# Cached-key scores of the sampled tokens: the products move from GpSimd to VectorE

## The chip, the cores and the metric

The kernel runs on one core of a Trainium2 chip. The metric is device time in microseconds (us) of one execution. PE is TensorE, DVE is VectorE, ACT is ScalarE, POOL is GpSimd and SP is SyncE, whose queue issues most of the loads.

## The reference, cut to what matters

One step of a two-layer decoder on 512 prompt tokens and 8 sampled tokens. Each sampled token attends to 512 cached keys, which lie in four pages of 128 keys, and to its own new key. There are 8 sub-heads of 64 elements. Everything is f32.

```python
k_past = cache_k[l, page_table].reshape(DB, past, N_SUB, HEAD_DIM)
k_all = jnp.concatenate([k_past, k], axis=1)
s = jnp.einsum('bqhd,bkhd->bhqk', q, k, preferred_element_type=jnp.float32) * (HEAD_DIM ** -0.5)
...
p = jax.nn.softmax(s, axis=-1)
```

After attention and a convolution branch come an output projection and a mixture of 16 experts.

## The kernel before

Both layers run the same program in a loop over `l`. Each engine has its own instruction list, written out by hand, and runs it strictly in order; semaphores join the lists. Tokens go in five tiles in the order `order = [SAMPLE, 0, 1, 2, 3]`; index `i` counts them, so `i = 0` is the tile of sampled tokens.

The stage that the change touches lies between the input projection and the prompt's softmax. For each tile, PE projects q, k and v (`qkv(i)`, 48 matmuls of L653), ACT squares and copies (`squares(i)`, L1114 to L1119), DVE normalizes and rotates (`rows_norm(i)`), PE transposes (`turn_qk(i)`), and ACT writes the keys to memory and copies the transposes out (`keys_out(i)`, L1129 and L1135).

Woven into that are the scores of the eight sampled tokens `b = 0..7` against their cached keys:

1. PE `spread(b)` (L679) copies the query of token `b` to all partitions in bank 7. There is one such bank, so `spread(b)` first waits until `replicate(b - 1)` has emptied the one before (`rep_ok`).
2. ACT `replicate(b)` (L1143) copies bank 7 into one of two halves of `q_rep`. It waits until the product of token `b - 2`, which read that half, is done (`k_used`).
3. POOL multiplies four pages by that query (L1298, 128x2048) into one half of `qk_prod`, which lies in the tile `w_last`, and counts up `k_used`.
4. DVE `score_sums(b)` waits for `k_used` and sums the products over 64 elements in four operations (L1487), one for each page, then counts up `prod_read`, which gives that half back to POOL.

SP loads the next four key pages into the slots that `k_used` frees (L499), then pages of values, and the second half of the output weights into `w_last` once all eight sums are done.

On PE the order is `qkv(i)`, `spread(2i-2)`, `turn_qk(i-1)`, and for `i < 4` `spread(2i-1)`, for `i = 2, 3, 4`; `spread(7)` and `turn_qk(4)` end it. `qkv(4)` waits near its end for `rep_ok` of the sixth copy. The first score matmul of the prompt (L717) waits for the eighth. On DVE the order is

```python
                convolve(2)
                rows_norm(1)
                rows_norm(2)
                score_sums(0)
                score_sums(1)
                convolve(3)
                rows_norm(3)
                score_sums(2)
                score_sums(3)
                rows_norm(4)
                score_sums(4)
                score_sums(5)
```

`convolve(c)` is one channel block of the depthwise convolution: one tensor_scalar (L1437) and 30 scalar_tensor_tensor (L1443), each on 512 elements with a drain behind it. `rows_norm(2)` and those after it wait for the write of an earlier tile's keys (`k_out`), since they overwrite the rows that are being written. After that DVE runs `softmax_a(n)` (masks and maxima, L1545 to L1550) and `softmax_b(n)` (L1557 to L1563) for 16 pairs of a query tile and a head, with the last two sums, 6 and 7, between them.

Of the kernel before, what the change touches and what calls it, by code (L numbers as in the profile page):

```python
# [21 lines left out]
ALU = mybir.AluOpType  # L22
ACT = mybir.ActivationFunctionType
AX = mybir.AxisListType.X
# [5 lines left out]
P = 128  # L30
D = 1024
KC = D // P
SEQ, DEC = 512, 8
# [5 lines left out]
AW = 512  # L39
PAGES = 4  # L40
# [137 lines left out]
def hybrid_step(nc, a, o, x_rows, xn_rows):  # L178
# [17 lines left out]
    with ExitStack() as ctx:  # L196
# [845 lines left out]
        def _(act):  # L1042
# [5 lines left out]
            with act.Fori(0, DEPTH) as l:  # L1048
# [55 lines left out]
                def squares(i):  # L1104
                    t = order[i]
                    n = rows_of[t]
                    act.wait_ge(qkv_ps, l * TILES + i + 1)
                    if i >= 1:
                        act.wait_ge(qsq_read, l * TILES + i)
                    else:  # L1110
                        act.wait_ge(st_ps, l + 1)
                    for j in range(2):
                        for h in range(SUBS):
                            act.activation(qk_sq[0:n, j, h * HD:(h + 1) * HD],  # L1114
                                           bank[2 * (i % 2) + j][rows_at(t, j), h * HD:(h + 1) * HD], ACT.Square,
                                           accum_out=ss[0:n, SUBS * j + h:SUBS * j + h + 1])
                    act.drain()
                    root(rs[0:n, 0:16], ss[0:n, 0:16], 1.0 / HD, n).then_inc(qsq_ok, 1)
                    act.activation(v_rows[0:n, t, :], bank[4][rows_at(t, 2), :], ACT.Copy).then_inc(v_ok, 1)  # L1119
                    act.wait_ge(v_ok, l * TILES + i + 1)  # L1120
                    dst = v_sample[at_l] if t == SAMPLE else v_prompt[at_l][:, t]
                    act.dma_start(dst.rearrange("a p n -> (a p) n"), v_rows[0:n, t, :]).then_inc(v_out, 16)
# [27 lines left out]
                replicate(1)  # L1150
                for i in range(2, TILES):
                    squares(i)
                    replicate(2 * i - 2)
                    keys_out(i - 1)
                    if i < 4:
                        replicate(2 * i - 1)
                replicate(7)
# [124 lines left out]
        @block.gpsimd  # L1282
        def _(pool):

            pool.dma_start(x_rows[0:SEQ, :], a["x_prompt"].rearrange("b s d -> (b s) d")).then_inc(y_add, 16)

            pool.dma_start(x_rows[TOK:TOK + P, :], a["x_prompt"].rearrange("b s d -> (b s) d")[0:P, :])\
                .then_inc(y_add, 16)
            pool.wait_ge(start_in, 48)
            with pool.Fori(0, DEPTH) as l:  # L1290

                with pool.Fori(0, 4) as g:
                    for half in range(2):
                        for j in range(4):
                            pool.wait_ge(page_in[half * 4 + j], l * 128 + g * 16 + 16)
                        pool.wait_ge(rep_ok, l * DEC + g * 2 + (half + 1))
                        pool.wait_ge(prod_read, l * DEC + g * 2 + (half + 1))
                        pool.tensor_tensor(  # L1298
                            qk_prod[:, half, :, :], pages[:, half * 4:half * 4 + 4, :],
                            q_rep[:, half:half + 1, :].to_broadcast([P, PAGES, AW]), ALU.mult)\  # L1300
                            .then_inc(k_used, 1)

                pool.wait_ge(rows_out, l * 160 + 160)
                pool.wait_ge(idx_ok, l + 1)
                pool.sem_inc(pool_tick, 1)

                def gather(e):
                    b = e % 2
                    if e >= 2:
                        pool.wait_ge(xt_ps, l * 2 * UNITS + 2 * (e - 2) + 2)  # L1310
                        pool.sem_inc(pool_tick, 1)
                    pool.indirect_dma_start(out=xe[:, b, :], out_offset=None, in_=xn_rows[:, :],  # L1312
                                            in_offset=bass.IndirectOffsetOnAxis(ap=rows_g[:, e:e + 1], axis=0),
                                            bounds_check=TOK - 1, oob_is_err=False).then_inc(xe_in[b], 16)

                def add_rows(e):
                    b = e % 2
                    pool.wait_ge(y_ok, l * 2 * UNITS + 2 * e + 3)
                    for i, rows in enumerate(halves_of(e)):
                        pool.wait_ge(y_add, adds_before(l, e) + 16 * i)  # L1320
                        pool.sem_inc(pool_tick, 1)
                        n, at = (P, UNITS + 1 + PAIRED.index(e)) if i else (rows.stop, e)
                        pool.indirect_dma_start(out=x_rows[:, :],  # L1323
                                                out_offset=bass.IndirectOffsetOnAxis(ap=rows_g[0:n, at:at + 1], axis=0),
                                                in_=ye[0:n, b, :], in_offset=None, compute_op=ALU.add)\
                            .then_inc(y_add, 16)

                gather(0)
                gather(1)
                gather(2)  # L1330
                for e in range(UNITS):
                    if e + 3 < UNITS:
                        gather(e + 3)
                    add_rows(e)
                pool.wait_ge(y_add, adds_before(l, UNITS))
                pool.wait_ge(spill_ok, l + 1)
                pool.sem_inc(pool_tick, 1)
                n_spill = pool.value_load(sp_i[0:1, 0:1], min_val=0, max_val=MAX_SPILL)
                before = pool.value_load(sp_i[0:1, 1:2], min_val=0, max_val=DEPTH * MAX_SPILL)
                with pool.If(n_spill > 0):  # L1340
                    with pool.Fori(0, n_spill) as i:
                        m = pool.snap(before + i)
                        pool.wait_ge(sp_rows, m + 1)
                        pool.sem_inc(pool_tick, 1)
                        pool.indirect_dma_start(
                            out=xe[:, 0, :], out_offset=None, in_=xn_rows[:, :],
                            in_offset=bass.IndirectOffsetOnAxis(ap=rows_g[:, UNITS:UNITS + 1], axis=0),
                            bounds_check=TOK - 1, oob_is_err=False).then_inc(sp_xe, 16)
                        pool.wait_ge(sp_y, m * 2 + 2)
                        pool.sem_inc(pool_tick, 1)  # L1350
                        pool.indirect_dma_start(
                            out=x_rows[:, :],
                            out_offset=bass.IndirectOffsetOnAxis(ap=rows_g[:, UNITS:UNITS + 1], axis=0),
                            in_=ye[:, 0, :], in_offset=None, compute_op=ALU.add).then_inc(sp_add, 16)
                        pool.wait_ge(sp_add, m * 16 + 16)
                pool.sem_inc(params_go, 1)
                pool.sem_inc(layer_go, 1)
# [3 lines left out]
        def _(v):  # L1361
            def tt(out, in0, in1, op):
                return v.tensor_tensor(out, in0, in1, op)  # L1363
# [24 lines left out]
            with v.Fori(0, DEPTH) as l:  # L1388
# [93 lines left out]

                def score_sums(b):

                    v.wait_ge(k_used, l * DEC + b + 1)
                    for g in range(PAGES):
                        last = v.tensor_reduce(sc_dec[:, g, b * SUBS:(b + 1) * SUBS],  # L1487
                                               qk_prod[:, b % 2, g, :].rearrange("p (h d) -> p h d", d=HD), AX, ALU.add)
                    last.then_inc(prod_read, 1)


# [132 lines left out]

                v.wait_ge(ut_ps, l + 1)
                softmax_a(0)
                softmax_a(1)
                for n in range(16):
                    softmax_b(n)
                    if n + 2 < 16:  # L1630
                        softmax_a(n + 2)
                    if n == 2:
                        score_sums(6)
                    if n == 3:
                        score_sums(7)
                        v.drain().then_inc(dec_in, 1)
                    if n == 6:
                        sampled_max()
                    if n == 7:
                        sampled_combine()  # L1640
                    if n == 8:
                        sampled_weights_out()
                    if n == 12:
                        centre()
                    if n == 14:
                        centre_sampled()
                    if n % 4 == 0 and n >= 4:
                        finish_rows(n // 4 - 1)
# [326 lines left out]
```

## Time and profile before

| what | value |
|---|---|
| median of 3 runs | 1705.57 us (1705.14 to 1705.75) |
| the profiled execution, its own time | 1714.76 us |
| its span from first to last instruction | 1712.8 us |
| PE busy | 1326.1 us, 77% |
| DVE busy | 653.1 us, 38% |
| ACT busy | 237.5 us, 14% |
| POOL busy | 152.3 us, 9% |

Busy shares are averages over stages with different limits. All durations and starts quoted later are from the one profiled execution, in which every time is counted from the start of the span. The 1.96 us between its span and its own time lie around the program.

### The profile page before, as it was taken

The numbers are of one execution on the slowest core, as the hardware profiler recorded it, in microseconds if no ns is written. First come the engines' busy times: TensorE is split into PE (matmuls) and PEld (weight loads), VectorE is DVE, ScalarE is ACT, GpSimd is POOL, SyncE is SP. The second block draws the span as 40 slices with busy tenths as digits, with TensorE's granted clock in tenths as the row PEclk, the third lists the DMA queues.
The fourth block names the chain that finished last, engine by engine and source line by source line (L and its number), as shares of the span: only waits on it lengthen the run. The fifth ranks groups of instructions, "written<-read, shape, count | busy, mean of one in ns | idle before, by whom it ended". The sixth has DMA issues, their size and how long they took to land.

```text
span 1712.8 us, 15348 instructions
## 1 busy us (share of the span) xinstructions
PE 1326.1 (77%) x4582; PEld 629.1 (37%) x4582; DVE 653.1 (38%) x1404; ACT 237.5 (14%) x736; POOL 152.3 (9%) x80
## 2 busy tenths in 40 slices
PE   2989964869659977869749898657895699596895
PEld 1543322335324433424335333233453344242342
DVE  3478668652342010100036777677325410001010
ACT  2011123331100000000020112232211000000000
POOL 0002222000000110101100022300000001101010
PEclk9998985789769998979969898757797799898898
DMA  8601223363246896979383022224812559979692
GB/s 267 227 1 58 73 68 111 104 243 151 95 168 235 310 339 262 343 271 336 75 291 130 1 69 74 70 97 123 319 75 94 208 218 332 350 261 342 257 326 75
DMA packets 102113, 318.96 MB, mean 186 GB/s; under 512 B 10488, under 2 KB 11058, under 8 KB 101932
## 3 DMA queue, kind: packets, MB, share of 16 engines
q1 hardware_dynamic: 84066, 275.49, 43.5%
q0 software_dynamic: 8048, 26.35, 6.5%
q10 hardware_dynamic: 9914, 16.09, 2.7%
q8 instruction: 40, 0.66, 0.2%
q14 instruction: 45, 0.37, 0.1%
HBM read 294.88 MB, written 33.87 MB: 192 GB/s over the span
## 4 chain that ended last, share of the span: by engine, by line
PE 61%; DMA 14%; DVE 9%; ACT 4%; issue 3%; SPq 3%; DVEq 3%; ACTq 1%; POOL 0%; POOLq 0%
PE bank L954 15%; PE bank L653 12%; PE bank L978 8%; PE bank L867 8%; PE bank L622 7%; DMA ring<-in_w_up 6%; DMA x<-in_w_up 5%; PE bank L581 3%; SPq L473 2%; ACT probs L1114 2%; DVE conv L1363 1%; DVE u_t L1363 1%; PE bank L623 1%; PE bank L783 1%; PE bank L738 1%
## 5 line engine op out<-in xcount | busy, mean ns | idle before, releaser
L954 PE MATMUL bank<-ring,probs 128*128 128x512 f32 (+1 forms) x704 | 296.3, 616 | 45.7 <-DMA x<-in_w_up 41.0
L1443 DVE SCALAR_TENSOR_TENSOR conv<-u_t,conv_w,conv 128x512 f32<-128x512 f32 x240 | 203.8, 849 | 44.1 <-issue 39.9
L653 PE MATMUL bank<-ring,feat 128*128 128x512 f32 (+1 forms) x480 | 205.7, 665 | 11.7 <-ACT v_rows L1119 11.7
L1363 DVE TENSOR_TENSOR probs<-bank,vec_g 128x512 f32<-128x512 f32 x52 | 33.7, 687 | 432.0 <-PE bank L581 432.0
L954 PEld LDWEIGHTS bank<-ring,probs 128*128 128x128 f32 (+1 forms) x704 | 112.5, 176 | 180.5 <-issue 180.2
L978 PE MATMUL bank<-ring,v_rows 128*128 128x512 f32 (+1 forms) x352 | 142.8, 599 | 1.5 <-ACT v_rows L1248 1.5
L622 PE MATMUL bank<-feat,ring 128*128 128x512 f32 x256 | 140.1, 641 | 2.2 <-DVE feat L1363 2.2
L653 PEld LDWEIGHTS bank<-ring,feat 128*128 128x128 f32 (+1 forms) x480 | 83.8, 190 | 135.6 <-issue 135.6
L954 PE MATMUL bank<-w_last,probs 128*128 128x512 f32 (+1 forms) x160 | 88.5, 636 | 41.0 <-DMA ring<-in_w_up 40.4
L1298 POOL TENSOR_TENSOR w_last<-x 128x2048 f32<-128x2048 f32 x16 | 74.0, 4647 | 456.9 <-ACT x L1143 305.2
L1323 POOL DMA_INDIRECT x_rows<-qk_t,rows_g x32 | 49.7, 1554 | 592.3 <-DVE qk_t L1870 545.1
L1870 DVE TENSOR_SCALAR qk_t<-bank,gate 128x512 f32<-128x512 f32 x26 | 19.5, 751 | 199.6 <-PE bank L983 199.6
L581 PE MATMUL bank<-const,qk_t 128*128 128x128 f32 (+1 forms) x210 | 34.0, 306 | 69.8 <-DMA probs<-in_conv_w 54.4
L954 PE MATMUL bank<-x,probs 128*128 128x512 f32 (+1 forms) x160 | 85.8, 619 | 0.0
L581 PE MATMUL bank<-const,probs 128*128 128x128 f32 (+1 forms) x152 | 32.8, 345 | 64.4 <-DVE probs L1563 51.7
L978 PEld LDWEIGHTS bank<-ring,v_rows 128*128 128x128 f32 (+1 forms) x352 | 55.0, 173 | 66.4 <-issue 66.0
L867 PE MATMUL bank<-w_last,feat 128*128 128x512 f32 (+1 forms) x160 | 70.1, 629 | 8.9 <-ACT feat L1216 8.9
L623 PEld LDWEIGHTS bank<-feat,ring 128*128 128x128 f32 x256 | 49.1, 192 | 62.2 <-issue 62.2
L1312 POOL DMA_INDIRECT qk_t<-xn_rows,rows_g x26 | 27.0, 1039 | 495.4 <-DVEq L1850 445.4
L978 PE MATMUL bank<-feat,v_rows 128*128 128x512 f32 (+1 forms) x160 | 70.7, 595 | 0.0
L867 PE MATMUL bank<-ring,feat 128*128 128x512 f32 (+1 forms) x160 | 63.9, 595 | 0.0
L1114 ACT ACTIVATE probs<-bank 128x64 f32<-128x64 f32 (+1 forms) x160 | 32.8, 258 | 202.1 <-PE bank L653 156.6
(240 smaller groups left out, 1322.1 us busy)
## 6 DMA issues: line engine op xcount, KB each, us to landing
ring<-in_w_gate SPq DMA_DIRECT2D x22, 2048.0 KB, 15.6
ring<-in_w_up SPq DMA_DIRECT2D x22, 2048.0 KB, 20.9
ring<-in_w_down SPq DMA_DIRECT2D x22, 2048.0 KB, 9.9
ring<-in_w_in SPq DMA_DIRECT2D x10, 2048.0 KB, 17.6
w_last<-in_w_gate SPq DMA_DIRECT2D x10, 2048.0 KB, 15.6
x<-in_w_up SPq DMA_DIRECT2D x10, 2048.0 KB, 21.0
feat<-in_w_down SPq DMA_DIRECT2D x10, 2048.0 KB, 16.6
x<-in_cache_k SPq DMA_DIRECT2D x64, 256.0 KB, 3.0
```

Of the source, the lines that this page charges most:

```text
L581: return pe.transpose(dst, src, ident[0:rows, 0:rows])
L622: pe.matmul(main[:, :], w, feat[:, k, 0:SEQ], start=(k == 0), stop=(k == KC - 1))
L623: mm = pe.matmul(smp, w, feat[:, k, SEQ:TOK], start=(k == 0), stop=(k == KC - 1))
L653: mm = pe.matmul(dst[j][rows_at(t, j), :], feat[:, k, cols(t)], ring[:, 2 + j, k * AW:(k + 1) * AW], start=(k == 0), stop=(k == KC - 1))
L867: mm = pe.matmul(bank[2 * (t % 2) + j][rows_at(t, j), :], feat[:, k, cols(t)], w[:, (k % 4) * D + j * AW:(k % 4) * D + (j + 1) * AW], star ...
L954: mm = pe.matmul(bank[2 + 2 * b + j][rows, :], xe_t[:, b, k, rows], slots[s][:, k * F:(k + 1) * F], start=(k == 0), stop=(k == KC - 1))
L978: mm = pe.matmul(bank[j][rows, :], hid_t[:, b, k, rows], slots[s][:, k * D + j * F:k * D + (j + 1) * F], start=(k == 0), stop=(k == FC - 1))
L1114: act.activation(qk_sq[0:n, j, h * HD:(h + 1) * HD], bank[2 * (i % 2) + j][rows_at(t, j), h * HD:(h + 1) * HD], ACT.Square, accum_out=ss[0 ...
L1298: pool.tensor_tensor(qk_prod[:, half, :, :], pages[:, half * 4:half * 4 + 4, :], q_rep[:, half:half + 1, :].to_broadcast([P, PAGES, AW]), ...
L1323: pool.indirect_dma_start(out=x_rows[:, :], out_offset=bass.IndirectOffsetOnAxis(ap=rows_g[0:n, at:at + 1], axis=0), in_=ye[0:n, b, :], in ...
L1363: return v.tensor_tensor(out, in0, in1, op)
L1443: v.scalar_tensor_tensor(acc, u_t[:, c, bass.ds(w, SEQ)], conv_w[:, c, bass.ds(w, 1)], acc, ALU.mult, ALU.add)
```

## The change

POOL's loop over the products goes. `score_sums(b)` on DVE now waits for the four pages and for the query's copy itself, multiplies, counts up `k_used`, drains, and sums all four pages in one operation. On ACT, `keys_out(i-1)` goes ahead of `replicate(2i-2)`. Sums 6 and 7 move from between the softmax steps 2 and 3 to behind `softmax_a(0)` and `softmax_a(1)`. All other orders stay, those of PE and SP among them.

```diff
                 for i in range(2, TILES):
                     squares(i)
+                    keys_out(i - 1)
                     replicate(2 * i - 2)
-                    keys_out(i - 1)
                     if i < 4:
                         replicate(2 * i - 1)
...
             with pool.Fori(0, DEPTH) as l:
-
-                with pool.Fori(0, 4) as g:
-                    for half in range(2):
-                        for j in range(4):
-                            pool.wait_ge(page_in[half * 4 + j], l * 128 + g * 16 + 16)
-                        pool.wait_ge(rep_ok, l * DEC + g * 2 + (half + 1))
-                        pool.wait_ge(prod_read, l * DEC + g * 2 + (half + 1))
-                        pool.tensor_tensor(
-                            qk_prod[:, half, :, :], pages[:, half * 4:half * 4 + 4, :],
-                            q_rep[:, half:half + 1, :].to_broadcast([P, PAGES, AW]), ALU.mult)\
-                            .then_inc(k_used, 1)
...
                 def score_sums(b):
 
-                    v.wait_ge(k_used, l * DEC + b + 1)
-                    for g in range(PAGES):
-                        last = v.tensor_reduce(sc_dec[:, g, b * SUBS:(b + 1) * SUBS],
-                                               qk_prod[:, b % 2, g, :].rearrange("p (h d) -> p h d", d=HD), AX, ALU.add)
+                    half = b % 2
+                    for j in range(PAGES):
+                        v.wait_ge(page_in[half * PAGES + j], l * 128 + (b // 2) * 16 + 16)
+                    v.wait_ge(rep_ok, l * DEC + b + 1)
+                    tt(qk_prod[:, half, :, :], pages[:, half * PAGES:half * PAGES + PAGES, :],
+                       q_rep[:, half:half + 1, :].to_broadcast([P, PAGES, AW]), ALU.mult).then_inc(k_used, 1)
+                    v.drain()
+                    last = v.tensor_reduce(sc_dec[:, :, b * SUBS:(b + 1) * SUBS],
+                                           qk_prod[:, half, :, :].rearrange("p g (h d) -> p g h d", d=HD), AX, ALU.add)
                     last.then_inc(prod_read, 1)
...
                 softmax_a(0)
+                score_sums(6)
                 softmax_a(1)
+                score_sums(7)
                 for n in range(16):
                     softmax_b(n)
                     if n + 2 < 16:
                         softmax_a(n + 2)
-                    if n == 2:
-                        score_sums(6)
                     if n == 3:
-                        score_sums(7)
                         v.drain().then_inc(dec_in, 1)
```

## Rows read from the trace of the kernel before

**Rows 1.** The page, chain that ended last, shares of the span by engine

```profile
PE 61%; DMA 14%; DVE 9%; ACT 4%; issue 3%; SPq 3%; DVEq 3%; ACTq 1%; POOL 0%; POOLq 0%
```

**Rows 2.** Stage table: length, busy time of PE, PEld, DVE, ACT, POOL, clock, DMA

```profile
112.00:262.00 150.00, 122.02 (x309) 50.68 (x308) 110.27 (x168) 32.23 (x189) 30.54 (x7) 0.85 0.20 60
```

**Rows 3.** Chain in order of time (start, us, what), first layer and one of the second

```profile
186.31 0.61 ACT x L1143
...
217.19 0.61 ACT x L1143
219.91 23.19 PE bank L653 x48
...
248.55 3.93 DMA out_k_prompt<-probs
...
1095.01 4.68 DMA out_k_prompt<-probs
```

**Rows 4.** POOL's instructions in order of time (start, us, what, idle before)

```profile
156.06 9.94 POOL L1298 TENSOR_TENSOR w_last<-x 128x2048 f32<-128x2048 f32 x2 [153.48 <-ACT x L1143]
195.63 9.18 POOL L1298 TENSOR_TENSOR w_last<-x 128x2048 f32<-128x2048 f32 x2 [29.63 <-DVE sc_dec L1487]
```

**Rows 5.** DVE's instructions in order of time, first layer

```profile
133.63 0.55 DVE L1437 TENSOR_SCALAR conv<-u_t,conv_w,vec 128x512 f32<-128x512 f32 x1
...
156.93 4.70 DVE L1443 SCALAR_TENSOR_TENSOR conv<-u_t,conv_w,conv 128x512 f32<-128x512 f32 x1 [0.20 <-issue]
...
166.75 0.75 DVE L1443 SCALAR_TENSOR_TENSOR conv<-u_t,conv_w,conv 128x512 f32<-128x512 f32 x1 [0.20 <-issue]
...
193.02 4.84 DVE L1487 TENSOR_REDUCE sc_dec<-w_last 128x8 f32<-128x512 f32 x8 [0.24 <-issue]
197.95 2.49 DVE L1437 TENSOR_SCALAR conv<-u_t,conv_w,vec 128x512 f32<-128x512 f32 x1
200.80 4.56 DVE L1443 SCALAR_TENSOR_TENSOR conv<-u_t,conv_w,conv 128x512 f32<-128x512 f32 x1 [0.36 <-issue]
...
233.76 0.25 DVE L1452 RECIPROCAL rs<-rs 128x16 f32<-128x16 f32 x1 [0.30 <-issue]
...
238.68 4.83 DVE L1487 TENSOR_REDUCE sc_dec<-w_last 128x8 f32<-128x512 f32 x8 [0.23 <-issue]
...
256.95 4.84 DVE L1487 TENSOR_REDUCE sc_dec<-w_last 128x8 f32<-128x512 f32 x8 [0.23 <-issue]
262.02 0.50 DVE L1363 TENSOR_TENSOR bank<-bank,const 128x128 f32<-128x128 f32 x2 [0.23 <-issue]
...
263.55 0.54 DVE L1550 TENSOR_SCALAR mx<-mx 128x2 f32<-128x2 f32 x1 [0.46 <-issue]
...
265.12 3.42 DVE L1550 TENSOR_SCALAR mx<-mx 128x2 f32<-128x2 f32 x1
268.45 0.15 DVE L1557 RECIPROCAL tmp<-zs 128x2 f32<-128x2 f32 x1
...
270.50 0.17 DVE L1550 TENSOR_SCALAR mx<-mx 128x2 f32<-128x2 f32 x1
```

**Rows 6.** DVE groups by line and shape: busy us, mean ns, idle before

```profile
L1692 DVE TENSOR_SCALAR x<-x,rs 128x1024 f32<-128x1024 f32 x8 | 6.0, 753 | 14.8 <-DMA x_rows<-x 14.8
L1363 DVE TENSOR_TENSOR conv<-conv,probs 128x2080 f32<-128x2080 f32 x2 | 4.7, 2326 | 0.1
L1809 DVE TENSOR_REDUCE conv<-v_rows 128x80 f32<-128x1280 f32 x2 | 3.0, 1486 | 0.1
```

**Rows 7.** Stage table around the third projection; clock is the third number from the end

```profile
157.70:163.70 6.00, 6.00 (x9) 2.65 (x9) 5.80 (x2) 0.60 (x1) 6.00 (x2) 0.54 0.38 110
163.70:181.30 17.60, 17.60 (x42) 7.51 (x41) 10.83 (x17) 0.00 (x0) 2.30 (x1) 1.00 0.38 115
```

**Rows 8.** SP's page issues in order of time, and their landing times

```profile
264.89 8.56 SPq L499 DMA_DIRECT2D x<-in_cache_v  x8
DMA to landing us min/median/max: 2.5/2.9/8.7
```

## The prediction, made before the changed kernel ran

> **What bounds the kernel now.** I read the chain that ended last first: PE holds 61% of the span, DVE 9%, POOL nothing [rows 1]. So POOL's work as such is worth nothing; it counts only through the engines that wait for it. Next the stage table: between 112 and 262 us, where the products lie, PE is busy 122 of 150 us and DVE 110 [rows 2]. In the chain there, the same figure repeats: a projection of 23 us on PE, squares on ACT, a query copy on ACT (L1143), the next projection [rows 3]. The reader is to see that the copy at 217.19 is followed by the projection at 219.91: the copy's partner on PE, `spread`, stands ahead of the projection in PE's list, so a late copy makes PE late. DVE's timeline comes last, for what stands ahead of each sum [rows 5].
>
> **What it removes.** POOL's product holds DVE up. Two run from 156.06 for 9.94 us [rows 4], and the convolution step that starts at 156.93 takes 4.70 us where the same step takes 0.75 at 166.75 [rows 5]; two such steps lose 7.9 us. The pair from 195.63 holds L1437 for 2.49 in place of 0.55 and an L1443 for 4.56 in place of 0.75, 5.75 us together [rows 4, 5]. The last pair meets the first two softmax steps: an idle of 0.46, an L1550 of 0.54 and one of 3.42 where 0.17 is usual, 4.1 us [rows 5]. That is 17.7 us of DVE time in each layer.
>
> **What it adds.** A product of 2048 f32 on DVE. Not in the trace, but 2080 elements, also with one repeated operand, take 2.326 us [rows 6], so 2.29. Bounds: below, the 0.753 of a 1024-element tensor_scalar [rows 6] doubled, 1.5; above, four times the 0.75 of a 512-element operation with two tensors [rows 5], 3.0. I take 2.29, the row of the same operation. The sum over 2048 in one operation: 1280 elements take 1.486 [rows 6], about a ns for each further one, so 2.3, against 4.84 / 2 = 2.42 for four [rows 5]; almost nothing is saved. With the drain, one sum costs 4.6 us from start to start, and the product ends 2.29 after it starts. Eight products are 18.3 us: DVE's total hardly moves. What matters is where they stand.
>
> **The path, first layer.** Before, POOL multiplied ahead, as soon as pages, copy and half were there. Now the product of token b stands behind everything that DVE has in front of `score_sums(b)`.
>
> 1. `score_sums(0)` starts at 193.02 [rows 5]. The product ends at 195.3, and only then may the third copy, `replicate(2)`, run, which ran at 186.31 [rows 3]. `spread(3)` waits for it, and the third prompt tile's projection behind that. PE is 9.1 us late. The swap on ACT puts `keys_out(1)` ahead, so that the key write which `rows_norm(2)` needs is not itself behind that copy; its place against the sums stays the same.
> 2. Two sums end at 202.2, and `convolve(3)` follows. Before, it took from 197.95 to the reciprocal at 233.76, 35.8 us, of which 5.75 was held: 30.1 without [rows 5]. `rows_norm(3)` so starts at 232.4; from its reciprocal to the sums it took 238.68 - 233.76 = 4.92 [rows 5]. `score_sums(2)` starts at 237.3 and its product ends at 239.6. The fifth copy, which ran at 217.19 [rows 3], may run at 239.65. PE is 22.5 us late, the 9.1 included. PE and ACT have nothing else that they may do: `spread(5)` stands ahead of `qkv(4)`, the squares of tile 4 behind `replicate(5)`.
> 3. The fourth product ends at 244.2, in time for the wait inside `qkv(4)`, which needs 23.2 us [rows 3]. DVE now idles until the squares of the last tile. `rows_norm(4)` then waits for the key write, which took 3.93 us and 4.68 in the second layer [rows 3]. Four key pages were being loaded at that time, on the product before; now those have long landed. I take 2.2, about the quickest landing of a page of the same size, 2.5 [rows 8], less what the issue overlaps. That gives back 1.7 and 2.5: late by 20.8.
> 4. Sums 4 and 5 cost 9.2 in place of 4.84 [rows 5], and the eighth copy and its way through PE end within that. The first softmax step starts at 287, against 262.02: late by 25.
> 5. From there to `softmax_b(0)` were 6.43 us, 268.45 - 262.02 [rows 5]; now 6.43 - 4.1 + 9.3 for sums 6 and 7, 11.6. Later 4.84 fall away where these sums stood. Late by 25.4. The softmax steps that had those sums as cover for PE's and ACT's turns may show 0.5 us of waiting: 26.
>
> The second layer has the same times with the longer write: 25.3. Sum 26 + 25.3 = 51.3, rounded to 52 for the copies' handovers. PE, ACT and SP go through the rest of the layer in the same order, so the delay stays: the expert weights are issued behind the pages in SP's list and start late by the same amount.
>
> **What costs nothing, and its cover.** SP's page loads wait for `k_used`. Those for tokens 2 to 5 are issued 30 us and more before use. Those for token 6 are issued after product 4, at 280; four at 8.56 / 8 = 1.07 each and 2.9 to land [rows 8] make 287, and the sum asks for them at 288.3. The cover is 1 us; with a landing of 8.7 [rows 8] it would cost some 4.5 in each layer. The 1.1 us of transposes that ACT now copies ahead of the query lie in ACT's wait for the product. The second half of the output weights is freed by sum 7, now at 298, not needed until the output projection.
>
> **The clock, weighed.** After the short waits of today, a projection's first 6 us run at a granted clock of 0.54, the rest at 1.00 [rows 7]: it starts at 1.2 GHz and rises to 2.4. Longer waits find the same low start already paid for, so I add nothing; if each of the four longer waits brought one more such stretch, half of 6 us each, it would be 12 us [rows 7]. The Trainium skill (TensorE: Matmul & The Clock Gate, "Why this matters for your kernels") advises against idle gaps between bursts of matmuls because the clock falls in them, which speaks against this change; taken by itself that would make the sum 12 higher. The trace agrees with the fall, but has it before the change too.
>
> **Rivals.**
> - *The held-up DVE is the price, and its end shows (faster).* For it: 17.7 us a layer, 4.1 of them on the chain at 265.12 [rows 5]; DVE has 40 us idle in the stage [rows 2], where products could hide. Then 4.1 and 1.7 or 2.5 come back in each layer, some 12 in all, 1693. Against it: product 2 would have to end by 217.19, and `convolve(3)` stands ahead of it until 232. That is the point that decides. Chance 0.02. The Trainium skill (SBUF — State Buffer, "Who interferes with whom") says that a GpSimd operation and a VectorE one with two SBUF inputs shut each other out for the whole instruction; the 4.70 agrees, and by that rule alone the change pays.
> - *The copies do not hold PE up,* because PE could run ahead some other way. What stays is 4.4 for sums 4 and 5 and 0.4 after, less the write: 5 or so for both layers, 1711; slower still, by 0.3%. Near no change it would be if DVE's waits took that as well. Chance 0.03, a third of it within the bound.
> - *More than the forecast:* pages for tokens 6 and 7 land late (9 for both layers), the key write stays slow (4.2), the clock costs as above (12). Any one gives 1762 to 1770. Chance 0.15.
>
> **The numbers.** The forecast has 0.8. The profiled execution took 1714.76, 9 above the median; the delay adds to either, so the median goes to 1705.57 + 52 = 1757.6. Products at the lower bound of 1.5 would take 0.8 off at seven places of each layer's path, 11 in all: 1746. At the upper bound of 3.0 they add 0.7 at the same places, 10 in all: 1768. With the late pages or the clock on top of the forecast 1770, with a little of both 1774. Range 1743 to 1774. 0.2% of the time, about what this measurement can tell from no change, is 3.4 us. Faster 0.02, same 0.02, slower 0.96.
>
> **What would show it.** Right: no POOL product, no DVE step of 4.7 us; two idle times of PE ahead of `spread` in each layer, some 9 us longer and 13 us longer than now; the fifth copy released by DVE's product 22 us later; the key write's wait about 2 us shorter; the stage from 112 us to the first softmax step 25 us longer. Wrong: products far from 2.3 us, a third projection that starts before the first product ends, or a shorter expert stage that gives the delay back.

## The result and the profile after

The changed kernel takes 1762.4 us (median of four runs, 1758.5 to 1763.9) against 1705.7 for the kernel before (1705.1 to 1710.3). The ratio is 1.0323 with a 95% interval of 1.0297 to 1.0348: slower by 56.7 us, where 52 were forecast. The profiled execution took 1761.1 us with a span of 1759.3.

The page, busy time by engine and the chain that ended last by engine:

```profile
PE 1320.3 (75%) x4582; PEld 628.5 (36%) x4582; DVE 652.6 (37%) x1372; ACT 237.5 (14%) x736; POOL 78.3 (4%) x64
...
PE 56%; DMA 14%; DVE 13%; DVEq 4%; ACT 4%; issue 4%; SPq 3%; ACTq 1%; POOL 0%; POOLq 0%
```

DVE is as busy as before (652.6 against 653.1 us), PE nearly so, and POOL has lost 74 us. DVE's figure is a balance, though: its products take 36.6 us, and they stand in place of the hold-ups by POOL, 17.7 us in each layer, which the page of before counts as busy time almost whole. What has changed beside POOL is the chain: DVE's share went from 9% to 13%, PE's from 61% to 56% [rows 1]. No engine is busier; one waits longer.

Which one, PE's timeline shows (start, us, what, and in brackets the idle time ahead and what ended it). L679 is `spread`, L653 the projection behind it:

```profile
158.23 1.59 PE L679 MATMUL bank<-v_rows,const 8*128 8x512 f32 x2 [3.54 <-ACT x L1143]
...
198.89 2.07 PE L679 MATMUL bank<-v_rows,const 8*128 8x512 f32 x2 [13.31 <-ACT x L1143]
200.89 23.66 PE L653 MATMUL bank<-ring,feat 128*128 128x512 f32 x48
...
243.44 2.07 PE L679 MATMUL bank<-v_rows,const 8*128 8x512 f32 x2 [16.82 <-ACT x L1143]
...
284.19 2.07 PE L679 MATMUL bank<-v_rows,const 8*128 8x512 f32 x2 [12.99 <-ACT x L1143]
...
289.79 1.22 PE L717 MATMUL bank<-qk_t 64*128 64x128 f32 x8 [1.63 <-issue]
```

The first `spread` of the stage waits 3.54 us for a query copy; in the kernel before all of them waited 3.5 to 3.6. The three after it wait 13.31, 16.82 and 12.99. The second layer has the same three at 13.32, 17.25 and 13.03. The projection behind the second long wait takes 23.50 us in the chain below, against 23.19 before [rows 3].

DVE's timeline tells what the copies waited for. Products are L1352 from `x` into `w_last`, sums are L1481:

```profile
195.85 2.29 DVE L1352 TENSOR_TENSOR w_last<-x 128x2048 f32<-128x2048 f32 x1 [0.86 <-issue]
198.23 2.29 DVE L1481 TENSOR_REDUCE sc_dec<-w_last 128x32 f32<-128x2048 f32 x1
...
205.19 0.55 DVE L1426 TENSOR_SCALAR conv<-u_t,conv_w,vec 128x512 f32<-128x512 f32 x1
...
235.24 0.25 DVE L1441 RECIPROCAL rs<-rs 128x16 f32<-128x16 f32 x1 [0.30 <-issue]
...
240.41 2.29 DVE L1352 TENSOR_TENSOR w_last<-x 128x2048 f32<-128x2048 f32 x1 [0.48 <-issue]
...
272.97 0.25 DVE L1441 RECIPROCAL rs<-rs 128x16 f32<-128x16 f32 x1 [23.31 <-ACT rs L1045]
276.46 1.29 DVE L1352 TENSOR_TENSOR probs<-bank,rs 128x512 f32<-128x512 f32 x2 [3.24 <-DMA out_k_prompt<-probs]
...
281.16 2.29 DVE L1352 TENSOR_TENSOR w_last<-x 128x2048 f32<-128x2048 f32 x1 [0.48 <-issue]
...
288.49 2.29 DVE L1481 TENSOR_REDUCE sc_dec<-w_last 128x32 f32<-128x2048 f32 x1 [0.47 <-issue]
291.01 0.50 DVE L1352 TENSOR_TENSOR bank<-bank,const 128x128 f32<-128x128 f32 x2 [0.23 <-PE bank L717]
...
292.51 2.29 DVE L1352 TENSOR_TENSOR w_last<-x 128x2048 f32<-128x2048 f32 x1 [0.19 <-issue]
```

Product 0 ends at 198.14, PE's wait at 198.89. Product 2, behind the whole of `convolve(3)`, ends at 242.70, PE's wait at 243.44. Product 4 ends at 283.45, PE's wait at 284.19. Behind sum 3, DVE, which had made PE wait, itself idles for 23.31 us until PE's late projection and ACT's squares have come round. The chain through the same place, in order of time, is this circle:

```profile
240.41 2.30 DVE w_last L1352
243.44 2.07 PE bank L679 x2
245.51 23.50 PE bank L653 x48
...
274.01 2.42 DMA out_k_prompt<-probs
...
281.16 2.29 DVE w_last L1352
...
292.51 2.29 DVE w_last L1352
```

### The profile page after: what moved, and what is told of

The parts are those of the page before. It is cut to its first block, busy times and chain, and to the rows that moved or that the text cites. A ratio compares the mean times of both kernels' runs of the same rounds, so it can differ in the third digit from the quotient of the medians.

```text
span 1759.3 us, 15248 instructions
## 1 busy us (share of the span) xinstructions
PE 1320.3 (75%) x4582; PEld 628.5 (36%) x4582; DVE 652.6 (37%) x1372; ACT 237.5 (14%) x736; POOL 78.3 (4%) x64
## 4 chain that ended last, share of the span: by engine, by line
PE 56%; DMA 14%; DVE 13%; DVEq 4%; ACT 4%; issue 4%; SPq 3%; ACTq 1%; POOL 0%; POOLq 0%
PE bank L954 15%; PE bank L653 9%; PE bank L978 8%; PE bank L867 7%; PE bank L622 7%; DMA ring<-in_w_up 6%; DMA x<-in_w_up 5%; PE bank L581 3%; DVE conv L1432 3%; SPq L473 2%; ACT probs L1114 1%; DVE w_last L1352 1%; DVE conv L1352 1%; DVE u_t L1352 1%; DVEq L1480 1%
## 5 line engine op out<-in xcount | busy, mean ns | idle before, releaser
L653 PE MATMUL bank<-ring,feat 128*128 128x512 f32 (+1 forms) x480 | 204.1, 662 | 11.7 <-ACT v_rows L1119 11.7
L1432 DVE SCALAR_TENSOR_TENSOR conv<-u_t,conv_w,conv 128x512 f32<-128x512 f32 x240 | 180.4, 752 | 44.1 <-issue 39.9
L1352 DVE TENSOR_TENSOR probs<-bank,vec_g 128x512 f32<-128x512 f32 x52 | 33.7, 687 | 431.1 <-PE bank L581 431.1
L653 PEld LDWEIGHTS bank<-ring,feat 128*128 128x128 f32 (+1 forms) x480 | 83.4, 189 | 134.5 <-issue 134.5
L679 PE MATMUL bank<-v_rows,const 8*128 8x512 f32 x32 | 25.0, 872 | 93.8 <-ACT x L1143 93.8
L1301 POOL DMA_INDIRECT qk_t<-xn_rows,rows_g x26 | 27.1, 1041 | 1075.6 <-DVEq L1843 1025.6
```

The source lines that it names most:

```text
L653: mm = pe.matmul(dst[j][rows_at(t, j), :], feat[:, k, cols(t)], ring[:, 2 + j, k * AW:(k + 1) * AW], start=(k == 0), stop=(k == KC - 1))
L1432: v.scalar_tensor_tensor(acc, u_t[:, c, bass.ds(w, SEQ)], conv_w[:, c, bass.ds(w, 1)], acc, ALU.mult, ALU.add)
```

## The experiments

The theory to be tested: *the products stand too far back in DVE's list, and the copies of later queries wait for them.* Rivals: the work itself, 16 products on a busy engine, is the price; the low clock after long waits is the price; or other parts of the change (the swap on ACT, the grouped sums) carry it. Ratios are to the kernel before on the same chip. Where no other base is named, the diff is against the changed kernel.

**All three pairs ahead.** The same work, but each pair of sums (0 and 1, 2 and 3, 4 and 5) goes ahead of what makes it late:

```diff
                 rows_norm(1)
-                rows_norm(2)
                 score_sums(0)
                 score_sums(1)
-                convolve(3)
-                rows_norm(3)
+                rows_norm(2)
                 score_sums(2)
                 score_sums(3)
-                rows_norm(4)
+                convolve(3)
+                rows_norm(3)
                 score_sums(4)
                 score_sums(5)
+                rows_norm(4)
```

> The changed kernel with the sums moved in VectorE's list alone: sums 0 and 1 ahead of rows_norm(2), sums 2 and 3 ahead of convolve(3), sums 4 and 5 ahead of rows_norm(4). The products are the same and as many. Theory of the waits (the query copies wait for products that stand too far back in VectorE's list, and PE waits for the copies): both long PE waits go, no step is held up by GpSimd any more, and the time falls from 1762 to 1693 to 1702, below the kernel before. Theory of the work (18 us of products a layer are added to VectorE, and that is the price wherever they stand): 1750 to 1762. Theory of the clock (longer PE idle times cost low clock beyond themselves): as the theory of the waits, but the projections themselves get shorter by several us.

Measured: 1708.4 us, ratio 1.0024 (1.0003 to 1.0045). By the ratios 51 of 55 us are gone with every product still on DVE, so the work is not the price. The level was missed, though: it is 6 us or more above what was expected. PE's timeline of this run shows a remainder:

```profile
187.75 2.07 PE L679 MATMUL bank<-v_rows,const 8*128 8x512 f32 x2 [5.01 <-ACT x L1143]
...
218.94 2.07 PE L679 MATMUL bank<-v_rows,const 8*128 8x512 f32 x2 [4.86 <-ACT x L1143]
```

The waits are 5.01 and 4.86, not the 3.5 of before. A candidate is the swap on ACT, which puts two copies of `keys_out` ahead of the query's copy.

**One pair alone.** First only sums 0 and 1 ahead of `rows_norm(2)`, then only sums 2 and 3 ahead of `convolve(3)`:

```diff
                 rows_norm(1)
-                rows_norm(2)
                 score_sums(0)
                 score_sums(1)
+                rows_norm(2)
```

> The changed kernel with only sums 0 and 1 moved ahead of rows_norm(2). Theory of the waits: the first long wait (9.8 us a layer) goes and the convolution behind it starts as much earlier, the second (13.6 more) stays: 1762 - 20 = 1742. Theory of the work: no change, 1755 to 1762.

Measured: 1738.5 us, ratio 1.0198 (1.0157 to 1.0239). PE's waits in the first layer are 5.00, 16.51 and 12.94; the second of them in PE's timeline:

```profile
228.50 2.07 PE L679 MATMUL bank<-v_rows,const 8*128 8x512 f32 x2 [16.51 <-ACT x L1143]
```

```diff
                 score_sums(1)
-                convolve(3)
-                rows_norm(3)
                 score_sums(2)
                 score_sums(3)
+                convolve(3)
+                rows_norm(3)
```

> The changed kernel with only sums 2 and 3 moved ahead of convolve(3). Theory of the waits: the first long wait stays, the second (13.6 us a layer) goes: 1762 - 27 = 1735. Theory of the work: no change, 1755 to 1762.

Measured: 1733.0 us, ratio 1.0169 (1.0124 to 1.0214). PE's waits are 13.31, 4.85 and 13.02; the second again:

```profile
226.41 2.07 PE L679 MATMUL bank<-v_rows,const 8*128 8x512 f32 x2 [4.85 <-ACT x L1143]
```

Each edit takes the wait that it was aimed at down to some 5 us and leaves the others. Against the changed kernel the first saves 1.25% of the time before, the second 1.54%, together 2.79 of the 2.99% that all three moves save: the two waits add up, as the forecast's steps 1 and 2 had it. The third pair was not moved by itself. What is left for it, 0.2%, is less than these ratios can tell (0.4% either way), although the first experiment brings the third wait down to 4.85 us as well: DVE then waits 4.42 us for the key write and 4.11 us for the first scores.

**Eight copies.** Products stay where the change put them, but each query has a place of its own, so that no copy waits for a product:

```diff
-        q_rep = half4
+        q_rep = ring[:, 0, :].rearrange("p (s n) -> p s n", n=AW)
...
-                    if b >= 2:
-                        act.wait_ge(k_used, l * DEC + b - 1)
-                    act.activation(q_rep[:, b % 2, :], bank[7][:, :], ACT.Copy).then_inc(rep_ok, 1)
+                    act.activation(q_rep[:, b, :], bank[7][:, :], ACT.Copy).then_inc(rep_ok, 1)
...
-                       q_rep[:, half:half + 1, :].to_broadcast([P, PAGES, AW]), ALU.mult).then_inc(k_used, 1)
+                       q_rep[:, b:b + 1, :].to_broadcast([P, PAGES, AW]), ALU.mult).then_inc(k_used, 1)
```

> The changed kernel with eight places for the query copies (in a slot of the weight ring that is free in this stage) in place of two, so that no copy waits for a product; VectorE's list is untouched, and convolve(3) still stands ahead of products 2 and 3. Theory of the waits: PE is not held any more; what stays is sums 4 to 7 on VectorE's path, less the hold-ups by GpSimd: 1708 to 1718. Theory of the work: 1750 to 1762, since VectorE does the same in the same order.

Measured: 1720.4 us, ratio 1.0104 (1.0069 to 1.0140), 2.4 us above the range expected, and 30 us below the one for the price of work. The link from product to copy to PE is what costs most: with it cut, 2.2 of 3.2% are gone with the list of DVE untouched. PE's waits are 5.01 and 4.86 again. What stays shows in the stage, where sums 4 and 5 are on the way to the softmax. Counted from the root (L1045) that ACT takes behind the layer's first squares, the softmax starts 4.2 us later in the first layer and 6.7 in the second than in the second profile of before that is described next. The prediction's second rival had priced this remainder at 1711, some 9 us less than was measured; the swap alone does not make up for it, as the same kernel without the swap shows further down.

**The kernel before, again,** for a second profile to set stages against.

> The kernel before, for a second profile beside the first, whose execution was 9 us above the median. If the 9 us lie in the stage with the products, the gap between the two traces (46 us) is too small by them and the cost of the change is near 56 us; if they lie in the load-bound expert stage, it is a matter of single executions. Either way 1697 to 1711.

Measured: 1708.0 us (one run) with a span of 1706.2. The first profile's extra time lies mostly where loads of expert weights set the pace: from the gather of the first layer's experts to the root behind the second layer's first squares 480.6 us in the first profile, 476.6 in this one, 476.3 in the changed kernel. So the delay is not given back there, and none is added. The span of the changed kernel is 53.1 us longer than this one.

**The swap alone,** on the kernel before:

```diff
+                    keys_out(i - 1)
                     replicate(2 * i - 2)
-                    keys_out(i - 1)
```

> The kernel before with one part of the change alone: on ScalarE keys_out(i-1) goes ahead of replicate(2i-2); the products stay on GpSimd. By the prediction's step, which called the swap free because ScalarE waits for the product anyway, it costs nothing only as long as there is such a wait. Here there is none: the copies run 1.4 us later three times a layer, two of them on PE's path, so 5 to 8 us: 1711 to 1715. If the swap is free in itself: 1703 to 1709.

Measured: 1712.6 us (12 runs), ratio 1.0028 (1.0011 to 1.0045), 4.8 us slower. Each of the three waits in a layer is longer by the copies put ahead. PE's timeline of this run:

```profile
189.05 2.07 PE L679 MATMUL bank<-v_rows,const 8*128 8x512 f32 x2 [5.02 <-ACT x L1143]
```

The three waits of a layer grow by 1.3 to 1.5 us each, 8.2 in all. The prompt's first softmax step comes 1.9 us later in the first layer and 3.8 in the second, which is the 4.8 measured and a little more. In the change itself the copies put ahead lie in ACT's waits for products 0, 2 and 4: 8.19, 11.85 and 8.01 us were still left of these in the first layer. What the change would take without the swap can't be measured in this order. `rows_norm(2)` waits for the write that `keys_out(1)` issues, product 0 stands behind `rows_norm(2)`, and the copy that without the swap stands ahead of `keys_out(1)` waits for product 0: the lists would wait for each other in a circle.

**All three pairs ahead, without the swap.** The first experiment with ACT's order of before:

```diff
-                    keys_out(i - 1)
                     replicate(2 * i - 2)
+                    keys_out(i - 1)
```

> The run with all six sums moved ahead, with ScalarE's order as in the kernel before (copies first). Theory of the waits, with the swap as its remaining cost: PE idle ahead of each spread goes back from 4.9 to 3.5 us, and the time to 1699 to 1703, at or below the kernel before. If the products' own time on VectorE is what remains: no change, 1706 to 1710.

Measured: 1707.0 us, ratio 0.9988 (0.9972 to 1.0003). That is 0.36% or 6 us better by the ratios than with the swap, and no different from the kernel before, with POOL's 17.7 us of hold-ups gone from each layer and 18.3 us of products in their place. It missed the expected 1699 to 1703 and lies where it was expected if the products' own time is what remains. DVE's timeline shows where DVE's freed time went:

```profile
253.43 1.29 DVE L1352 TENSOR_TENSOR probs<-bank,rs 128x512 f32<-128x512 f32 x2 [5.86 <-DMA out_k_prompt<-probs]
...
261.75 0.50 DVE L1352 TENSOR_TENSOR bank<-bank,const 128x128 f32<-128x128 f32 x2 [4.11 <-PE bank L717]
263.26 2.29 DVE L1352 TENSOR_TENSOR w_last<-x 128x2048 f32<-128x2048 f32 x1 [0.19 <-issue]
```

DVE comes earlier and waits longer for the key write (5.86 us) and for the first scores (4.11 us); then sums 6 and 7 stand on the softmax's path. The order leaves 10 us of idle time on DVE just ahead of the place where 9 us of sums are in the way.

**Sum 6 into that idle time.** The kernel of the experiment just above, with sum 6 right behind `rows_norm(4)`; the diff is against that kernel:

```diff
                 rows_norm(4)
+                score_sums(6)
...
                 softmax_a(0)
-                score_sums(6)
```

> The same with sum 6 right behind rows_norm(4), where VectorE sat idle for 4.1 us until the first scores came from PE. Theory of the waits: the 4.6 us of that sum vanish in the idle time, so 6 to 8 us less than the run without it for both layers: 1692 to 1697. If PE or ScalarE bound the softmax steps there: no change against that run.

Measured: 1698.4 us (11 runs), ratio 0.9952 (0.9935 to 0.9968): faster than the kernel before by half a percent, with 1 outside the interval, and a little above the range expected.

**Both sums into it,** sum 6 ahead of `rows_norm(4)`, in the wait for the key write, and sum 7 behind it, in the wait for the scores; the diff is against the kernel with sum 6 moved:

```diff
+                score_sums(6)
                 rows_norm(4)
-                score_sums(6)
+                score_sums(7)
...
                 softmax_a(1)
-                score_sums(7)
```

> The fastest run so far (sum 6 behind rows_norm(4)), with sum 6 ahead of rows_norm(4), in the 4.4 us in which VectorE waits for the key write, and sum 7 behind it, in the wait for the first scores. Theory of the waits: one more sum of 4.6 us leaves the path, up to 3.9 come back as rows_norm(4) starts late: 1 to 4 us a layer less, 1691 to 1697. If the late rows_norm(4) costs more than the sum: 1698 to 1704.

Measured: 1693.5 us (seven runs), ratio 0.9919 (0.9890 to 0.9949), the lowest median of all and within what was expected; its interval overlaps that of the kernel with sum 6 alone. DVE's timeline:

```profile
245.64 2.29 DVE L1352 TENSOR_TENSOR w_last<-x 128x2048 f32<-128x2048 f32 x1 [1.12 <-ACT x L1143]
...
250.69 1.29 DVE L1352 TENSOR_TENSOR probs<-bank,rs 128x512 f32<-128x512 f32 x2 [0.21 <-issue]
...
255.53 2.29 DVE L1352 TENSOR_TENSOR w_last<-x 128x2048 f32<-128x2048 f32 x1 [0.41 <-issue]
...
260.43 0.50 DVE L1352 TENSOR_TENSOR bank<-bank,const 128x128 f32<-128x128 f32 x2 [0.23 <-issue]
```

The waits of 5.86 and 4.11 us are now 0.21 and 0.23: the products stand where DVE waited. The first query tile's attention output comes 152.5 and 152.2 us after the root behind the layer's first squares, against 161.4 and 159.5 in the second profile of before.

**Each product twice,** in the changed kernel, to count the products on the path:

```diff
                     v.wait_ge(rep_ok, l * DEC + b + 1)
+                    tt(qk_prod[:, half, :, :], pages[:, half * PAGES:half * PAGES + PAGES, :],
+                       q_rep[:, half:half + 1, :].to_broadcast([P, PAGES, AW]), ALU.mult)
+                    v.drain()
                     tt(qk_prod[:, half, :, :], pages[:, half * PAGES:half * PAGES + PAGES, :],
```

> The changed kernel with every product done twice, into the same place, and counted after the second. Theory of the waits: 2.4 us more for each product that stands on the path, which are seven of the eight in each layer (0, 1, 2 ahead of the fifth copy, then 4 to 7), so 14 x 2.4 = 33 us: 1762 + 33 = 1795. If the products are hidden and only the order counts: 1762 to 1768. If all 16 lie on the path: 1800.

Measured: 1795.8 us, ratio 1.0504 (1.0462 to 1.0547). That is 33.4 us more by the medians, 30.9 by the ratios, so 15.4 to 16.7 in a layer. PE's timeline shows what one of them costs:

```profile
197.67 2.07 PE L679 MATMUL bank<-v_rows,const 8*128 8x512 f32 x2 [15.69 <-ACT x L1143]
```

This wait was 13.31 with one product, 2.38 less; the second, with two more products ahead of it, grew by 4.73 and the third by 2.71. So some 6.5 to 7 of a layer's 8 products lie on the path; the forecast had counted seven.

**The grouped sums alone,** on the kernel before (POOL still multiplies):

```diff
-                    for g in range(PAGES):
-                        last = v.tensor_reduce(sc_dec[:, g, b * SUBS:(b + 1) * SUBS],
-                                               qk_prod[:, b % 2, g, :].rearrange("p (h d) -> p h d", d=HD), AX, ALU.add)
+                    last = v.tensor_reduce(sc_dec[:, :, b * SUBS:(b + 1) * SUBS],
+                                           qk_prod[:, b % 2, :, :].rearrange("p g (h d) -> p g h d", d=HD), AX, ALU.add)
```

> The kernel before with one part alone: one sum over four pages in place of four; products on GpSimd, orders as before. By the prediction 2.3 in place of 2.4 us, nothing to be measured: within 3 us of the kernel before. If the wider sum were slower in this layout (64 groups, outputs 64 apart), more than that, slower.

Measured: 1707.5 us (12 runs), ratio 0.9999 (0.9979 to 1.0019): nothing. The group of the sums in this run (busy us, mean ns of one, idle ahead):

```profile
L1486 DVE TENSOR_REDUCE sc_dec<-w_last 128x32 f32<-128x2048 f32 x16 | 36.0, 2282 | 1.4 <-issue 1.4
```

One takes 2.28 us, where four of before took 2.42.

**Eight copies without the swap.** The eight-copies kernel with ACT's order of before:

```diff
-                    keys_out(i - 1)
                     replicate(2 * i - 2)
+                    keys_out(i - 1)
```

> The run with eight places for the copies, with ScalarE's order as in the kernel before. Theory of the waits, with the swap's 5 to 8 us as a separate cost: 1712 to 1716, against 1720 with the swap, and PE idle ahead of each spread back at 3.5 us. If the swap is nothing: 1718 to 1722.

Measured: 1724.3 us, ratio 1.0090 (1.0057 to 1.0123), a miss: no gain that can be told from the 1.0104 with the swap. PE's waits are back at 3.5 us, but DVE's timelines show what took that gain, first with the swap, then without it:

```profile
250.71 1.29 DVE L1350 TENSOR_TENSOR probs<-bank,rs 128x512 f32<-128x512 f32 x2 [3.68 <-DMA out_k_prompt<-probs]
```

```profile
250.23 1.29 DVE L1350 TENSOR_TENSOR probs<-bank,rs 128x512 f32<-128x512 f32 x2 [5.55 <-DMA out_k_prompt<-probs]
```

The wait for the key write grew by 1.87 us. Without the swap the write is issued earlier, at 244.58 in place of 247.83, but it takes 5.63 us in place of 2.86. Counted from the root behind the layer's first squares, the step behind it starts 0.86 us earlier and the softmax 0.9 and 0.7 us earlier in the two layers. So where DVE's steps behind that write set the end of the stage, the swap is worth nearly nothing. Behind the attention the profiled execution also took 3.5 and 5.6 us longer up to the gather than the one with the swap. That one was the fastest of its five (1714.0 us), so this may be the spread of executions; the cause stays open.

## Why the prediction was right, point by point

Its chain held link by link, and so did most sizes.

- *What it removes.* True. No convolution step takes 4.7 us any more, and `convolve(3)`, which now stands on the path, takes 30.05 us (205.19 to 235.24) with 30.1 reckoned in step 2. No run took the hold-ups away alone, so what they cost in the kernel before is not shown. The group of all convolution steps in the changed kernel, with that of the products and sums (busy us, mean ns of one, idle ahead):

```profile
L1432 DVE SCALAR_TENSOR_TENSOR conv<-u_t,conv_w,conv 128x512 f32<-128x512 f32 x240 | 180.4, 752 | 44.1 <-issue 39.9
...
L1352 DVE TENSOR_TENSOR w_last<-x 128x2048 f32<-128x2048 f32 x16 | 36.6, 2288 | 4.3 <-issue 4.0
...
L1481 DVE TENSOR_REDUCE sc_dec<-w_last 128x32 f32<-128x2048 f32 x16 | 36.6, 2286 | 2.2 <-issue 0.9
```

- *What it adds.* 2.29 us for a product and 2.29 for a sum, as priced from the row of the same operation [rows 6]. The wide bounds were not needed.
- *Step 1,* the third copy behind product 0: PE waits 13.31 us where it waited 3.60, 9.7 more, forecast 9.1. The missing 0.6 is a gap of 0.86 us ahead of product 0, where 0.24 stood ahead of sum 0 [rows 5].
- *Step 2,* the fifth copy behind `convolve(3)`: the wait of 16.82 adds 13.3, 23.0 together, forecast 22.5. A gap of 0.48 stands ahead of product 2, where 0.23 stood ahead of sum 2 [rows 5].
- *Step 3,* the key write: 2.42 us, and 2.47 in the second layer, against the 2.2 taken and 3.93 and 4.68 before [rows 3].
- *Steps 4 and 5.* Against the second profile of before, the first softmax step comes 26.5 and 26.3 us later (forecast 25 and 24.3), the first attention output 27.3 and 27.1 (forecast 26 and 25.3). Step 5 itself came out as worked: the stretch between these two marks grew by 0.84 in each layer, forecast 1.0. In step 4 the eighth copy's way through PE had no room to spare: the row at 291.01 names PE's scores as what the first softmax step waited for last, 0.23 us behind sum 5, as long as the usual gap there [rows 5].
- *The signs.* All came, with one thing told too narrowly: a third PE wait of 13 us, ahead of `spread(7)`. It is product 4 of step 4, counted in the sum on DVE's side.
- *The mis-sized term* is the handovers, for which the sum had 0.7 us for both layers together and which took about 1.5 to 2 in each. In the first layer, beside the 0.6 of step 1, 0.25 in step 2 and 0.2 of the key write there is 0.4 in step 4: from sum 4's product to the first softmax step it took 9.85 us (281.16 to 291.01), 4.78 more than before where 4.36 were reckoned, with a gap of 0.47 ahead of sum 5. By spans the delay is then 53.1 us, forecast 51.3; the rest to 56.7 is within the spread of the runs on either side.
- *The clock.* The stage table around the projection behind the 13.31 us wait (clock is the third number from the end):

```profile
200.80:206.80 6.00, 6.00 (x9) 2.54 (x9) 5.46 (x4) 0.60 (x1) 0.00 (x0) 0.52 0.69 202
206.80:224.40 17.60, 17.60 (x42) 7.59 (x40) 13.54 (x19) 0.00 (x0) 0.00 (x0) 1.00 0.10 39
```

  0.52 for 6 us and then 1.00, as behind a wait of 3.5 us before [rows 7]. The low start did not get longer. The four projections behind the first two long waits of both layers took 93.3 us together (each from the end of the `spread` ahead of it to the start of the one behind), against 91.5 to 93.1 in the seven traces whose waits are 3.5 us. So the clock cost 2 us at most in both layers. With all three pairs ahead they took 90.6 us, 2.6 less of the 51 that were saved: the clock is not the price.
- *The rivals.* The held-up DVE as the price falls by its own point of decision: product 2 would have had to end by 217, and ended at 242.7. Where the list lets it end early, as with all three pairs ahead, the loss goes, and with sums 6 and 7 in DVE's idle time too the sign turns: 0.9919 in the best order. The copies do hold PE up: without that link 2.2 of the 3.2% are gone. Of the mechanisms in "more than the forecast" none appeared, though the time lies at its lower edge: the sum for token 6 waited 0.19 us ahead of its product, the key write was quick, the clock cost nothing.

So the 3.2% are the price of places, not of work. In parts: the grouped sums 0; the swap up to 0.3% where ACT has no wait to hide it in, and by the trace hidden in the change, though that was not tried; the products on DVE, +3.2% where the change put them and -0.8% where DVE was idle. Those two have the same products and the same sums.

## What to carry to other kernels

When an operation moves from one engine to another, its place in the new engine's in-order list matters more than its duration: look up who waits for its semaphore, and what stands ahead of it in the list. Here products of 2.3 us, one of them behind a convolution of 30 us, made PE wait for 13 to 17 us, through a copy that waited for a buffer. A busy time that stays the same to 0.1% says nothing about this, the less so as time in which an engine is held up counts as busy; the list of idle times ahead of each instruction, with what ended them, shows both the damage and the places where the operation could stand for nothing.

## What the hardware showed beside that

- Sums are not held by POOL's products as other operations are. In the kernel before, sums 0 and 1 took 4.84 us from 193.02 with a POOL product running from 195.63, no more than the 2.47 and 2.46 of sums 6 and 7 (275.25 and 280.04), which ran after POOL's last product had ended at 268.52. An L1437 beside a POOL product took 2.49 for 0.55, and a step on 128x2 elements 3.42 for 0.17 [rows 4, 5].
- The gap ahead of a product that waits for four pages and a copy is 0.86 us for token 0 and 0.48 for tokens 2 and 4, with all of them done long before, where 0.23 or 0.24 stand ahead of the sums of before, which wait for one semaphore. With all three pairs ahead it is 0.50 for token 0 with the same waits, so their number is at most a part of it; it was not tried by itself.
- The write of a tile's keys took 2.4 to 2.5 us with no key pages being loaded beside it, 3.9 to 4.7 when they were [rows 3]. In the two eight-copies runs the first layer's write took 2.86 us when it was issued at 247.83 and 5.63 when it was issued at 244.58, with the last key pages issued by 246.8 and 248.1. This fits, but that the pages are the cause was argued from the order of the issues, not tried.
